# Vectors, tables and both tiles of x loaded from ScalarE's queue instead of SyncE's

### What does this kernel compute?

```python
c_act = jax.nn.silu(c)
mods = (c_act @ w_ada[l] + b_ada[l]).astype(h.dtype)
(sh1, sc1, gt1, sh2, sc2, gt2, sh3, sc3, gt3) = jnp.split(mods, 3 * N_SUBLAYERS, axis=-1)
u = modulate(h, sh1, sc1)                       # h * (1 + scale) + shift
f = swiglu(u, ffn1_w1[l], ffn1_w3[l], ffn1_w2[l])
h = layer_norm(DEEPNORM_ALPHA * h + FFN_RESIDUAL_WEIGHT * (1.0 + gt1[:, None, :]) * f, ln1_g[l], ln1_b[l])
...   # attention and pooling mixer, then a second swiglu, in the same manner
```

### Which lines change?

The loads of `vec`, `tables` and the two tiles of x leave SyncE's program and become the first work of ScalarE's program, ahead of its table load. Their destinations, sources and semaphores stay as they are. SyncE issues ada piece 1 directly behind ada piece 0.

```diff
@@ block.sync
             sp.dma_start(c_one, t["c"]).then_inc(c_in, 16)
             load(PLACE["ada", 0])
-            sp.dma_start(vec[:, :], t["vec"]).then_inc(vec_in, 16)
-            sp.dma_start(tables[:, :], t["tables"]).then_inc(tables_in, 16)
-            for tile in range(2):
-                sp.dma_start(h[tile][:, :], t["x_rows"][tile]).then_inc(x_in, 16)
             for kind, x in ORDER[1:]:
@@ block.scalar
+            act.dma_start(vec[:, :], t["vec"]).then_inc(vec_in, 16)
+            act.dma_start(tables[:, :], t["tables"]).then_inc(tables_in, 16)
+            for tile in range(2):
+                act.dma_start(h[tile][:, :], t["x_rows"][tile]).then_inc(x_in, 16)
             load_table(ACT.Silu)
             act.wait_ge(c_spread, 1)
```

### What did one profiled run look like?

The page is one execution under the profiler, slowest core; times in us unless marked ns, Lnnn a source line. Parts: engine busy times, 40 slices in busy tenths (PEclk is TensorE's granted clock), DMA queues, the critical chain, the costliest instruction groups (busy, mean ns, idle before and its releaser), DMA issues.

```text
span 405.8 us, 4529 instructions; the slowest of 8 cores (401.5 to 405.8 us)
## 1 busy us (share of the span) xinstructions
PE 369.2 (91%) x1664; PEld 288.7 (71%) x1664; DVE 321.4 (79%) x503; ACT 201.1 (50%) x312; POOL 7.0 (2%) x16
## 2 busy tenths in 40 slices
PE   3347989999999999999999999989989999999993
PEld 1315568888888888888888888764668887888871
DVE  0558772794858987968899998995789999999867
ACT  2114363553345444443615538167569776777440
POOL 0000000000000000000000030000000000010000
PEclk9985989999999999999999999999999999999997
DMA  7999999799999899998989998489999999989801
GB/s 203 313 300 337 302 329 335 268 327 283 334 334 350 288 338 339 325 302 295 338 284 304 341 299 301 174 258 310 338 326 363 323 327 333 346 292 301 317 1 52
DMA packets 14119, 120.06 MB, mean 296 GB/s; under 512 B 1489, under 2 KB 2513, under 8 KB 6034
## 3 DMA queue, kind: packets, MB, share of 16 engines
q1 hardware_dynamic: 13634, 118.33, 88.3%
q0 software_dynamic: 464, 1.45, 1.3%
HBM read 119.25 MB, written 0.52 MB: 295 GB/s over the span
## 4 chain that ended last, share of the span: by engine, by line
PE 75%; DMA 13%; DVE 6%; SPq 2%; ACT 1%; issue 1%; POOL 0%; DVEq 0%; ACTq 0%
PE ps L452 15%; PE ps L454 15%; PE ps L453 15%; DMA raw<-up 10%; PE ps L491 7%; PE ps L493 7%; PE ps L492 7%; DMA w_raw<-down 3%; PE ps L627 3%; PE ps L478 2%; SPq L376 1%; PE ps L650 1%; PE ps L597 1%; DVE piece L958 1%; DVE h L1030 1%
## 5 line engine op out<-in xcount | busy, mean ns | idle before, releaser
L452 PE MATMUL ps<-high,u_hi 128*128 128x512 f32 (+1 forms) x296 | 120.6, 407 | 11.6 <-DVE low L346 10.4
L346 DVE TENSOR_TENSOR low<-raw,high 128x1024 fp32r<-128x1024 f32 (+1 forms) x100 | 115.4, 1198 | 12.6 <-ACT high L731 12.4
L454 PE MATMUL ps<-high,u_lo 128*128 128x512 f32 (+1 forms) x296 | 116.6, 394 | 0.0
L453 PE MATMUL ps<-low,u_hi 128*128 128x512 f32 (+1 forms) x296 | 116.2, 393 | 0.0
L731 ACT ACTIVATE high<-raw 128x1024 fp32r<-128x1024 f32 (+1 forms) x100 | 97.6, 1036 | 5.3 <-DMA raw<-up 4.9
L958 DVE SCALAR_TENSOR_TENSOR piece<-piece,c_row 128x1024 f32<-128x1024 f32 x72 | 84.7, 1220 | 15.6 <-DMA piece<-ada 15.6
L452 PEld LDWEIGHTS ps<-high,u_hi 128*128 128x128 f32 x296 | 56.6, 191 | 26.1 <-DVE low L346 11.7
L454 PEld LDWEIGHTS ps<-high,u_lo 128*128 128x128 f32 x296 | 56.5, 191 | 12.5
L453 PEld LDWEIGHTS ps<-low,u_hi 128*128 128x128 f32 x296 | 56.8, 192 | 11.2 <-issue 0.2
L491 PE MATMUL ps<-w_hi,gt_hi 128*128 128x512 f32 (+1 forms) x154 | 56.5, 367 | 0.7 <-DVE gt_lo L945 0.6
L493 PE MATMUL ps<-w_hi,gt_lo 128*128 128x512 f32 (+1 forms) x154 | 55.8, 362 | 0.0
(11 more groups left out here) (117 smaller groups left out, 252.1 us busy)
## 6 DMA issues: line engine op xcount, KB each, us to landing
raw<-up SPq DMA_DIRECT2D x22, 2048.0 KB, 16.4
piece<-ada SPq DMA_DIRECT2D x17, 2048.0 KB, 15.9
w_raw<-down SPq DMA_DIRECT2D x20, 1024.0 KB, 9.3
raw<-w_in SPq DMA_DIRECT2D x2, 2048.0 KB, 17.2
raw<-w_out SPq DMA_DIRECT2D x2, 2048.0 KB, 14.2
piece<-ada SPq DMA_DIRECT2D x4, 512.0 KB, 33.6
piece<-down SPq DMA_DIRECT2D x2, 1024.0 KB, 15.2
h<-x_rows SPq DMA_DIRECT2D x2, 512.0 KB, 12.6
```

The costliest lines, as they stand in the source:

```text
L346: eng.tensor_tensor(low[s][:, k, 0:n], raw[s][:, k, 0:n], high[w % HIGH][:, k, 0:n].bitcast(f32), ALU.subtract).then_inc(low_ok, 1)
L452: pe.matmul(out, x_h, high[hs][:, k, 0:n], start=(k == 0), stop=False)
L453: pe.matmul(out, x_h, low[ls][:, k, 0:n], start=False, stop=False)
L454: mm = pe.matmul(out, x_l, high[hs][:, k, 0:n], start=False, stop=(k == last))
```

### How fast was the old version?

| | before |
|---|---|
| time, median of 3 runs | 438.92 us (438.14 to 439.84) |
| span of the profiled execution, slowest core | 405.8 us (cores 401.5 to 405.8) |
| TensorE matmul busy | 369.2 us, 91% |
| VectorE busy | 321.4 us, 79% |
| ScalarE busy | 201.1 us, 50% |
| read from HBM | 119.25 MB |
| mean rate of the transfers | 296 GB/s |
| mean granted TensorE clock by core | 0.975 to 0.983 |

### What did the forecast say?

The prediction took transfers as the limit where the change acts, with TensorE nearly unbroken after panel 1. Piece 1 7.6 us late, less 2.4 us slack, left about 5 us: 444 us, between 438.2 and 450.

### What happened to the run time?

The kernel now needs 2.5% more time.

| | before | after |
|---|---|---|
| time, median | 438.92 us | 450.16 us |
| ratio, 95% interval | | 1.025 (1.0157 to 1.0343) |
| span of the profiled execution | 405.8 us | 447.8 us |
| mean granted TensorE clock, all cores | 0.975 to 0.983 | 0.863 to 0.871 |
| first transpose of x, median of 8 cores | 16.8 us | 30.7 us |

A forecast was written before the change was run, and what follows sets the result against it.

The forecast's parts named there:

- no byte is saved and the transfers keep their rate: Early transfers: 1.4 MB leaves the place between ada pieces 0 and 1, yet panel 1 still lands near 52.6 us.
- small rows on a second queue wait a large row's time for each packet: Transfer engines: 4 KB rows of x on ScalarE's queue alternate packet by packet with SyncE's 16 KB rows.
- The price of a turn, 0.95 us: Transfer engines: about 0.95 us a packet, read off w_pool; one 16 KB row takes 0.89 us at 296 GB/s.
- x would come at 28: Load of x: 7.7 MB at 296 GB/s takes 26 us, so x lands at about 28 us instead of 17.
- 24 turns: ScalarE's queue after vec: 24 packets for an engine, letting 6.3 MB of SyncE's backlog pass beside 1.4 MB.
- piece 1 would start 7.6 us late on VectorE: VectorE, ada piece 1: start at 28 + 3.65 = 31.6 us instead of 23.99, 7.6 us late.
- 2.4 us of it is slack: ScalarE before panel 1: its 2.39 us wait absorbs 2.4 us of the 7.6 us delay.
- The sum, 5 us and 444 us: Whole kernel: 7.6 us late less 2.4 us slack leaves about 5 us, giving 444 us.
- the upper bound of 450: Whole kernel: with 32 full turns x lands near 34 us and the time is 450 us.
- The strongest way to the other side: Queues share by bytes, x lands by 17 us, time stays 438.9 us; chance of within 0.5% was 0.30.
- The rival that the second queue, or TensorE's longer idle time at the start, brings a lower clock: Whole run, raised with the experiments: 430 us or more beside 405.9, clock near 0.87; no chance given.
- The prediction had it slip in so: Load of vec on ScalarE's queue: it gets in ahead of ada piece 0, so its 8 packets are not counted.

### Why was the prediction right in kind and too small in size?

The main cause of the loss: both tiles of x, moved to a second queue, came at about 30.7 us instead of 16.8 (median of eight cores), since their 4 KB rows took turns, packet by packet, with a backlog of 16 KB rows on the same transfer engines. From 6 to 28 us the queue of the large rows had 388 packets and 5.69 MB, that of the small ones 390 packets and 1.24 MB. VectorE's order puts x ahead of ada piece 1, so the passes over that piece began 10.9 us later on the slowest core (10.4 in the median), and TensorE, busy for 340 of its last 355 us, ended that much later. With x alone put back on the first queue the ratio to the kernel before was 1.0004.

Step by step:

- That no byte is saved and the transfers keep their rate: right. They moved 304 GB/s over the first 60 us with and without the change, and panel 1 landed at 52.0 us where it had landed at 52.6.
- That small rows on a second queue wait a large row's time for each packet: right, and shown. With the large rows cut to 4 KB, in the same order and with the same bytes, x came at 17.3 instead of 31.3. The price of a turn, 0.95 us, had been read from one load of weights on GpSimd's queue; 0.91 us was measured from 6 to 28 us. That reading was lucky: the same sum over the same two loads gives 0.38 us in the trace of the changed kernel and 0.53 in a second trace of the kernel before. The Trainium skill, page "DMA: Bandwidth & Descriptors", section Queues, rings and completion order, says that each engine goes round its queues a packet at a time; the trace agrees, with 388 packets to 390. The page has a packet as typically 9 to 17 descriptors, where the packets that alternated here are single rows (from 15 to 16 us 16 of each queue on the 16 engines); the measurement decides.
- That x would come at 28: 3 us short. It was 24 turns for an engine, 6.3 MB of the backlog, where 7.44 MB went ahead of x. The turns were too few for two reasons that the trace shows. Behind vec ScalarE's queue had 432 packets where 24 turns on 16 engines are 384, as 48 small packets took turns as well. And only 6 of them went between 3.4 us, when vec had landed, and 6 us, while 29 of SyncE's did.
- That piece 1 would start 7.6 us late on VectorE: 10.9 in the trace, by the same 3 us.
- That 2.4 us of it is slack: this step failed. The 2.4 us wait for panel 1 was read from one core, and the other seven waited 1.01, 0.86 and five times not at all; in a second trace of the kernel before the longest wait was 0.95 and four cores had none. A core without that wait passes on the whole delay. The core that had waited 2.39 us began panel 1 only 7.9 us later after the change (52.63 to 60.56), one that had not waited 11.9 us later (49.14 to 61.01), and that one is now the slowest. In the median of eight cores, at equal clock, the start of panel 1 moved by 10.9 us (49.4 to 60.3), and the time by 11.1.
- The sum, 5 us and 444 us, was therefore too small twice, by 3 us for x and by about 2 for the slack. The time is 450.16 us, just above the upper bound of 450, which had been reckoned for x at 34 us: x came at 31, but without the slack. That the bound came so near the time is luck, as the two errors cancel in it.
- The strongest way to the other side, queues that share by bytes, did not happen: 5.69 MB to 1.24.

The rival that the second queue, or TensorE's longer idle time at the start, brings a lower clock for the whole run was worth asking, as the traces show 0.98 before and 0.87 after. It is excluded: beside each other on one chip the changed kernel took 416.81 us and the kernel before 405.75, both with the clock near 0.98. That ScalarE now issues four loads before its own work cost nothing either: silu(c) began at 6.17 us instead of 6.16.

Across the experiments the time follows the start of panel 1. It moved by 0.2, 3.0, 3.6, 5.8 and 10.9 us, and the time against that of the kernel before by -0.6, 2.4, 3.5, 5.7 and 11.1, in this order: x alone back on the first queue, the large rows cut to 4 KB, SyncE held until x had landed, VectorE taking piece 1 ahead of x, and the change as it is. With SyncE held, 3.5 us stayed lost to the bubble in the transfers. With VectorE taking piece 1 first, x was as late as in the changed kernel and 5.4 of the 11.1 us came back: about half of the loss went through that one place of VectorE's order. How the other half is made up was not taken apart.

### What carries over to other kernels?

A second queue gave no bandwidth here (304 GB/s with and without it) and no precedence over a backlog: before moving a load to one, count its packets for an engine and multiply by the packet size of the backlog it will meet. A small load that the next work waits for belongs in the busy queue at its place in the order, or its competitor's rows have to be as small as its own. Read slack on every core, not only on the one that the page shows: here the slowest core's wait was the longest of eight, and another core ended last once it was used up.

### What did the runs show of the hardware that was not expected?

- Two queues took turns one for one whatever their rows: 388 to 390 packets with rows of 16 KB against 4 KB, 329 to 330 with rows of 4 KB on both. In bytes the first shared 82% to 18%. Counted over the whole time until x was in, it looks uneven (504 packets to 432 behind vec, and 656 to 432), as the first queue has the engines to itself before the other's rows begin and after most engines have finished theirs.
- Vec, first on its queue, landed 2.6 us after its issue, against 10.4 behind ada piece 0 in SyncE's queue. The prediction had it slip in so; tables, issued 0.4 us later, needed 13.6 us.
- Panel 1 is reached at 47.8 to 51.1 us by the eight cores of one execution of the kernel before, and the same load is waited for by some and not by others. Differences of a few us between cores are there before any change.
- A run at a mean granted clock of 0.865 had TensorE busy for 402.8 us with the same 1664 matmuls that took 368.3 us at 0.987. From 100 to 200 us, with TensorE busy throughout, the granted clock was 0.81 in the changed kernel's first trace and 1.00 (2.4 GHz) in that of the kernel before.
